# RWKV output normalisation moved into the chunk loop, and sample states updated from rows that TensorE repeats

### Which function is being tuned?

```python
# one step per token; the prompt runs it in chunks of 128, each of the 8 samples takes one step
sa = einsum('bhvk,bhk->bhv', S, a_t)                       # a_t = -kk, b_t = kk * a
S  = S * w_t[:, :, None, :] + sa[..., None] * b_t[:, :, None, :] + v_t[..., None] * k_t[:, :, None, :]
y  = einsum('bhvk,bhk->bhv', S, r_t)
...
mu  = mean(y, -1); var = mean(square(y - mu), -1)           # per head, 64 values
y   = (y - mu) * rsqrt(var + eps) * g
bonus = sum(rh * kh * rk, -1) * vh
ya  = (y + bonus) * gate
out = concatenate([ya, yb], -1) @ mix0_w_out                # output projection
```

### What was edited?

The sum, the centring, the squares and the variance of each chunk's output are taken chunk by chunk: for chunk `g - 1` in two pieces inside chunk `g`, for the last chunk behind the loop; squares are made by VectorE into a buffer of their own. The samples' step is rewritten: TensorE repeats each value row (and each `S a` row) over 64 rows by a product whose weights are one column read 64 times, VectorE multiplies the PSUM rows by the key factors and adds them to the state. The prompt's four output tiles stand between the samples' later steps. The turn-taking generators are gone: each engine has one fixed order. `ytok` moves to `slot[1]`, so `slot[0]` is loaded after the last chunk and `slot[1]` after `o3`.

```diff
-        rwkv_space = Space([r[0][:, r[2]:] for r in r0.free] + [slot[1][:, :]])
+        rwkv_space = Space([r[0][:, r[2]:] for r in r0.free] + [slot[0][:, :]])
-        ytok = slot[0][:, 0:4 * TP]...
+        ytok = slot[1][:, 0:4 * TP]...
+        def dve_chunk_norm(dve, h, g):
+            v = nc.vector
+            y = ytok[:, g, h].rearrange("p j (q n) -> p (j q) n", q=2)
+            k = slice(8 * g + 4 * h, 8 * g + 4 * h + 4)
+            dve.wait_ge(*rw[h]["dve"].at("y", g))
+            v.tensor_reduce(nsum[:, k], y, mybir.AxisListType.X, ALU.add).then_inc(*rn_c[h].step("sum"))
+            dve.wait_ge(*rn_c[h].at("sum", g))
+            v.scalar_tensor_tensor(y, bc(nsum[:, k], SUB), -1.0 / SUB, y, ALU.mult, ALU.add).then_inc(*rn_c[h].step("yc"))
+            yield
+            dve.wait_ge(*rn_c[h].at("yc", g))
...
+            v.tensor_tensor(ysq, y, y, ALU.mult).then_inc(*rn_c[h].step("sq"))
+            dve.wait_ge(*rn_c[h].at("sq", g))
+            v.tensor_reduce(nvar[:, k], ysq, mybir.AxisListType.X, ALU.add).then_inc(*rn_c[h].step("var"))
+            yield
         def dve_rwkv(dve):
...
                 for g in range(NG):
+                    centred = dve_chunk_norm(dve, h, g - 1) if g else iter(())
...
                     v.tensor_tensor(b.tp16, ps[:, Y:Y + 2, 0:256], b.tp8,
                                     ALU.add).then_inc(*rd.step("t16"))
                     yield
+                    next(centred, None)
                     yield
                     after(rp, "tt")
                     v.tensor_tensor(b.tt, ...).then_inc(*rd.step("tt"))
                     yield
+                    next(centred, None)
                     yield
...
+        def dve_rwkv1(dve):
+            v.tensor_tensor(xk, uas(4), bc(V("kk", 0, 4), NS), ALU.mult).then_inc(*sd.step("kkr"))
             for h in range(2):
+                for _ in dve_chunk_norm(dve, h, NG - 1):
+                    pass
+            after(sp_, "norm")
...
+            after(sp_, "v")
+            for j in range(4):
+                v.tensor_tensor(spread[:, j], by_s(j), bc(xkp[:, j, :], 64), ALU.mult).then_inc(*sd.step(f"v{j}"))
+            after(sp_, "bonus")
+            v.tensor_tensor(xbo, ps[:, 0, 32:64]..., uas(8), ALU.mult).then_inc(*sd.step("bon"))
             after(rn_a, "sd")
             v.reciprocal(nvar, nvar).then_inc(*rn_d.step("ri"))
             after(rn_d, "ri")
             for k in range(4):
+                v.tensor_tensor(y, y, f.unsqueeze(3).to_broadcast([P, NG, 2, SUB]), ALU.mult).then_inc(*rn_d.step(f"n{k}"))
+            dve.wait_ge(s_sst, 16)
+            after(sa, "w")
+            for j in range(4):
+                after(spj, "sa", j)
+                v.tensor_tensor(sst[:, j], sst[:, j], bc(xw[:, j, :], 64), ALU.mult).then_inc(*sdj.step("sw"))
+                after(sdj, "sw", j)
+                after(sd, f"v{j}")
+                v.tensor_tensor(sst[:, j], sst[:, j], spread[:, j], ALU.add).then_inc(*sdj.step("sv"))
+                after(sdj, "sv", j)
+                v.tensor_tensor(spread[:, j], by_s(j), bc(xb[:, j, :], 64), ALU.mult).then_inc(*sdj.step("u"))
+                after(sdj, "u", j)
+                v.tensor_tensor(sst[:, j], sst[:, j], spread[:, j], ALU.add).then_inc(*sdj.step("s"))
+            def prompt(k):
                 after(rn_p, f"t{k}")
...
                 v.scalar_tensor_tensor(yln[k % 2], ps[:, k, :], V("rln", k), bon_all[:, k, :], ALU.mult, ALU.add)
                 v.tensor_tensor(ua[:, k, 1:TP + 1], yln[k % 2], gg[:, k, 0:TP], ALU.mult).then_inc(*rn_d.step(f"o{k}"))
+            prompt(0)
+            prompt(1)
             after(sp2, "mean")
             v.tensor_tensor(xyc, xy, ps[:, 5, 0:32]..., ALU.subtract).then_inc(*sd2.step("yc"))
+            prompt(2)
...
+            prompt(3)

         def pe_rwkv1(pe):
...
+            for h in range(2):
+                pe.wait_ge(*rw[h]["dve"].at("y", NG - 1))
             after(sa, "sq")
+            pe.matmul(ps[:, 0, 0:32], C("ones64"), flat(xq), start=True, stop=True).then_inc(*sp_.step("norm"))
+            for j in range(4):
+                for b in range(NS):
+                    for r in halves:
+                        mm = pe.matmul(by_s(j)[r, b, :], uas(8)[r, j, b:b + 1].to_broadcast([64, 64]), C("ident64")[r], ...)
+            mm.then_inc(*sp_.step("v"))
             after(sd, "rkw")
+            pe.matmul(ps[:, 0, 32:64], C("ones64"), flat(xbo), ...).then_inc(*sp_.step("bonus"))
             pe.wait_ge(s_sst, 16)
             for j in range(4):
+                after(sd, f"v{j}")
+                for b in range(NS):
+                    for r in halves:
+                        mm = pe.matmul(by_s(j)[r, b, :], xan[r, j, b:b + 1].to_broadcast([64, 64]), sst[r, j, b, :], ...)
                 mm.then_inc(*spj.step("sa"))
+            after(sd, "bon")
+            for k in range(4):
+                pe.wait_ge(*rn_d.at(f"n{k}"))
+                for g in range(NG):
+                    mm = pe.transpose(ps[:, k, L * g:L * g + L], ytok[:, g, k // 2, k % 2, :], C("ident"))
+                mm.then_inc(*rn_p.step(f"t{k}"))
             for j in range(4):
+                after(sdj, "s", j)
                 for b in range(NS):
+                    for r in halves:
+                        mm = pe.matmul(ps[r, 4, NS * j + b:NS * j + b + 1], sst[r, j, b, :], ua[r, j, TP + 1 + b:TP + 2 + b], ...)
+                mm.then_inc(*spy.step("y"))
...
@@ sync
+            sp.dma_start(slot[0][:, :], dram["w"][w0]).then_inc(s_w[0], 16)
+            sp.wait_ge(*rn_d.at("o3"))
             sp.dma_start(slot[1][:, :], dram["w"][w0 + 1]).then_inc(s_w[1], 16)
-            sp.wait_ge(*rn_d.at("o3"))
-            sp.dma_start(slot[0][:, :], dram["w"][w0]).then_inc(s_w[0], 16)
```

More of the change, by code:

```diff
@@ L221, in program @@
         rb_t = sb("rb", T)
+        ysq_t = sb("y_squares", 4 * SUB)
         free = sb("free", 8 * T)
@@ L454, in program @@
         crow, nmrow, nmtrow = tmp[0], tmp[1], rt
-        rwkv_space = Space([r[0][:, r[2]:] for r in r0.free] + [slot[1][:, :]])
+        rwkv_space = Space([r[0][:, r[2]:] for r in r0.free] + [slot[0][:, :]])
         kkr = pjw[:, :].rearrange("p (j t) -> p j t", j=4)
-        ytok = slot[0][:, 0:4 * TP].rearrange("p (g h j n) -> p g h j n", g=NG, h=2, j=2)
-        bon_all = slot[0][:, 4 * TP:8 * TP].rearrange("p (j t) -> p j t", j=4)
+        ytok = slot[1][:, 0:4 * TP].rearrange("p (g h j n) -> p g h j n", g=NG, h=2, j=2)
+        bon_all = slot[1][:, 4 * TP:8 * TP].rearrange("p (j t) -> p j t", j=4)
         ksq = [sqr[1][:, 0:TP], free[:, 2 * T:2 * T + TP]]
-        ysq = pjw[:, :]
-        yln = [ysq[:, k * TP:k * TP + TP] for k in range(2)]
+        yln = [pjw[:, k * TP:k * TP + TP] for k in range(2)]
         class RwkvBuffers:
@@ L539, in in_rounds @@
                     next(parts[1])
+        rn_c = [Steps(sem(f"rwkv_norm_half{h}"), ["sum", "yc", "sq", "var"]) for h in range(2)]
+        ysq = ysq_t[:, :].rearrange("p (k n) -> p k n", n=SUB)
+        def dve_chunk_norm(dve, h, g):
[8 more added lines that the diff above has]
+            dve.wait_ge(*rn_c[h].at("yc", g))
+            if h:
+                dve.wait_ge(*rn_c[0].at("var", g))
+            elif g:
+                dve.wait_ge(*rn_c[1].at("var", g - 1))
+            v.tensor_tensor(ysq, y, y, ALU.mult).then_inc(*rn_c[h].step("sq"))
+            dve.wait_ge(*rn_c[h].at("sq", g))
+            v.tensor_reduce(nvar[:, k], ysq, mybir.AxisListType.X, ALU.add).then_inc(*rn_c[h].step("var"))
+            yield
         def dve_rwkv(dve):
@@ L892, in pe_rwkv @@
             in_rounds(half)
-        rn_d = Steps(sem("rwkv_norm_dve"), ["sum", "mean", "yc", "var", "ri", "yn", *[f"{x}{k}" for k in range(4) for x in "lo"]])
-        rn_a = Steps(sem("rwkv_norm_act"), ["sq", "sd"])
-        rn_p = Steps(sem("rwkv_norm_pe"), [f"t{k}" for k in range(4)])
-        def dve_rnorm(dve):
+        r1 = Space([pieces[0][:, 1024:], *pieces[1:]])
+        sst = r1.take(4, NS, 64)
+        spread = xg[:, 0:4, 0:TP].rearrange("p j (s n) -> p j s n", s=NS)
+        xk, xq, xn, xkk, xw, xa, xkp, xb, xan, xbo, xy, xyc, xr = [r1.take(4, NS) for _ in range(13)]
@@ new lines, in program @@
+        rs_sem = {k: sem(f"rwkv1_{k}") for k in ("pe", "dve", "act")}
+        sd = Steps(rs_sem["dve"], ["kkr", "floor", "a1", "ka", "kp", "rinv", "kk", "an", "b", "rk", "rkw",
+                                   "v0", "v1", "v2", "v3", "bon"])
+        sdj = Steps(sem("rwkv1_states"), ["sw", "sv", "u", "s"])
+        sd2 = Steps(sem("rwkv1_norm"), ["yc", "rinv2", "yn", "yl", "yg", "out"])
+        sa = Steps(rs_sem["act"], ["w", "sq", "norm", "y", "ysq", "ysd"])
+        sp_ = Steps(rs_sem["pe"], ["norm", "v", "bonus"])
@@ new lines, in program @@
+        spj = Steps(sem("rwkv1_spread"), ["sa"])
+        spy = Steps(sem("rwkv1_read"), ["y"])
+        sp2 = Steps(sem("rwkv1_means"), ["mean", "var"])
```

(165 more changed lines are left out.)

### What did one profiled run look like?

How to read it: one execution, slowest core, us unless ns; L and a number is a source line. 1 busy time by engine, 2 the same in 40 slices (tenths; PEclk the granted TensorE clock), 3 DMA queues, 4 the chain that set the end, 5 groups by cost and what they waited for, 6 DMA issues and landing times.

```text
span 2057.4 us, 39793 instructions
## 1 busy us (share of the span) xinstructions
PE 1927.8 (94%) x16927; PEld 1789.6 (87%) x16927; DVE 962.7 (47%) x1497; ACT 661.7 (32%) x910; POOL 71.4 (3%) x70
## 2 busy tenths in 40 slices
PE   7999898996889999999999989999999899999999
PEld 6988876884569999999899966667999799999988
DVE  5655644566125422432556555556631742244244
ACT  4332313332024322332341133345322432233222
POOL 0000002000010000001000000000001000000100
PEclk9999966997699999999999999999999999999999
DMA  5331110002212232333133335444232133333321
GB/s 192 95 113 42 39 44 2 3 4 74 105 62 70 89 90 90 91 93 112 51 120 94 90 116 193 186 184 156 92 92 82 62 92 92 92 93 91 88 97 63
DMA packets 44758, 186.88 MB, mean 91 GB/s; under 512 B 5480, under 2 KB 5992, under 8 KB 39272
## 3 DMA queue, kind: packets, MB, share of 16 engines
q1 hardware_dynamic: 44648, 185.27, 27.6%
HBM read 160.48 MB, written 24.77 MB: 90 GB/s over the span
## 4 chain that ended last, share of the span: by engine, by line
PE 86%; DVE 8%; ACT 2%; issue 2%; DMA 0%; DVEq 0%; SPq 0%; ACTq 0%; POOL 0%; POOLq 0%
PE ps L2218 53%; PE ps L2104 7%; PE ps L1761 3%; PE ps L335 3%; PE ps L746 3%; PE ps L2169 1%; DVE h_a L1992 1%; PE ps L2375 1%; PE ps L2179 1%; PE ps L2163 1%; PE ps L1786 1%; PE ps L353 1%; DVE free L425 1%; ACT w_high L2205 1%; PE ps L2159 1%
## 5 line engine op out<-in xcount | busy, mean ns | idle before, releaser
L2209 DVE TENSOR_TENSOR w_low<-slot,w_high 128x1024 fp32r<-128x1024 f32 x240 | 293.7, 1224 | 493.0 <-ACT w_high L2205 492.8
L2205 ACT ACTIVATE w_high<-slot 128x1024 fp32r<-128x1024 f32 x240 | 254.3, 1060 | 742.4 <-PE ps L2218 687.0
L2218 PE MATMUL ps<-x_high,w_high 128*128 128x260 f32 x1616 | 330.5, 286 | 6.4 <-issue 4.8
L2218 PE MATMUL ps<-x_high,w_low 128*128 128x260 f32 x1616 | 325.8, 283 | 0.0
L2218 PE MATMUL ps<-x_low,w_high 128*128 128x260 f32 x1616 | 325.6, 283 | 0.0
L2218 PE MATMUL ps<-hidden_high,w_high 128*128 128x260 f32 x1536 | 310.8, 283 | 0.1
L2218 PE MATMUL ps<-hidden_high,w_low 128*128 128x260 f32 x1536 | 309.5, 283 | 0.0
L2218 PE MATMUL ps<-hidden_low,w_high 128*128 128x260 f32 x1536 | 309.0, 283 | 0.0
L2218 PEld LDWEIGHTS ps<-x_high,w_high 128*128 128x128 f32 x1616 | 251.4, 189 | 9.2 <-issue 7.6
L2218 PEld LDWEIGHTS ps<-x_high,w_low 128*128 128x128 f32 x1616 | 249.5, 189 | 0.0
L2218 PEld LDWEIGHTS ps<-x_low,w_high 128*128 128x128 f32 x1616 | 249.1, 189 | 0.0
(11 more groups left out here) (554 smaller groups left out, 2514.3 us busy)
## 6 DMA issues: line engine op xcount, KB each, us to landing
slot<-in_w SPq DMA_DIRECT2D x240, 512.0 KB, 3.8
h_a<-in_rst SPq DMA_DIRECT2D x16, 1024.0 KB, 4.9
out_rst_o<-h_a SPq DMA_DIRECT2D x16, 1024.0 KB, 3.9
slot<-in_w SPq DMA_DIRECT2D x2, 2048.0 KB, 8.6
h_a<-in_x SPq DMA_DIRECT2D x4, 520.0 KB, 5.3
h_a<-in_x SPq DMA_DIRECT2D x1, 2080.0 KB, 8.0
out_y<-h_a SPq DMA_DIRECT2D x8, 260.0 KB
con<-in_con SPq DMA_DIRECT2D x1, 2062.0 KB, 15.5
```

The source lines that it names most:

```text
L2205: nc.scalar.activation(wh[c % 2], raw[c % 4], ACT.Copy).then_inc(s_wh, 1)
L2209: nc.vector.tensor_tensor(wl[c % 2], raw[c % 4], wh[c % 2].bitcast(F32), ALU.subtract).then_inc(s_wl, 1)
L2218: mm = pe.matmul(ps[:, 2 * par + hf, 0:HALF], w[c % 2][:, at], y(kt, hf), start=(start and kt == 0 and w is wh and y is x), stop=(stop and ...
```

### How long did it take before?

| what | before |
|---|---|
| median of three runs (lowest to highest) | 2063.67 us (2063.45 to 2065.5) |
| profiled execution: its time / its span | 2059.21 us / 2057.4 us |
| busy in the span: PE, DVE, ACT | 1927.8 us (94%), 962.7 us (47%), 661.7 us (32%) |
| 464 to 481 us, last chunk: PE, DVE, ACT busy, granted clock | 15.05, 6.58, 4.12 us, 1.00 |
| 481 to 490 us | 0.64, 6.14, 3.31 us, 0.53 |
| 490 to 500 us | 6.47, 7.02, 3.30 us, 0.57 |
| 512 to 530 us | 12.46, 7.72, 0.00 us, 0.50 |
| 530 to 538 us | 7.22, 0.23, 0.38 us, 0.50 |
| 542 to 546 us, first 4 us of the output projection | 4.00, 0.00, 0.00 us, 0.50 |
| 550 to 555 us | 5.00, 0.00, 1.10 us, 1.00 |
| one VectorE step on 128 x 32 in this stage | 0.18 to 0.19 us, a reciprocal 0.35 us |

### What was predicted before the run?

After the change VectorE was expected to limit the stage end to end; its 60.5 us would shrink by 30.5, less 1.2 for centring in the loop, net about 29 us: 2035 us, range 2029 to 2042.

### What happened to the run time?

Change in run time: -1.5%.

| what | before | after |
|---|---|---|
| median (lowest to highest) of 4 runs each | 2063.56 us (2059.5 to 2065.5) | 2030.06 us (2027.14 to 2033.05) |
| ratio of the times, 95% interval | | 0.9846, 0.9822 to 0.987 |
| profiled execution: its time / its span | 2059.21 / 2057.4 us | 2029.7 / 2027.9 us |
| busy in the span: PE, DVE, ACT | 1927.8, 962.7, 661.7 us | 1914.0, 966.7, 654.9 us |
| stage: start of the loop's last output tile to the projection's first matmul | 480.89 to 541.93: 61.0 us | 481.94 to 514.04: 32.1 us |

The kernel is faster by 33.5 us between the medians, and by 29.5 us between the two profiled spans; the interval of the ratio is 27 to 37 us, so both fit. VectorE is as busy over the span as before. It did not get less work, it waits less. The stage is read from one profiled execution of each kernel.

The account below looks back on a forecast made before the run.

Parts of the forecast that it names:

- four relays at half clock: Stage before the change: four state tiles, each a relay of TensorE and VectorE at half clock, about 8 us each.
- a bare tail of 10 us: Stage before the change, after the four state tiles: a tail of 10 us with every hop on the chain.
- set the pace from end to end: Stage after the change: VectorE expected to be the limit from end to end.
- Centring of the last chunk and the key steps: Start of the new stage: eight steps on 256 columns, 3.3 us, then small key steps, ending near 5.5 us.
- The repeated value rows: TensorE early in the new stage: 64 products, 2.1 us at full clock, 4.2 at half, done before the key steps end.
- The eight multiplications on 512 columns: VectorE after the key steps: four of PSUM rows, four normalising, about 0.62 us each; with two small steps, reach 11.3.
- Sixteen state steps: VectorE on the sample states: sixteen dependent steps of 0.67 us plus a gap, 11.2 us, ending at 22.5.
- The tail: From 22.5 to 29.8, projection at 30.0: three prompt tiles hide read-out, mean and variance; small steps and the fourth tile follow.
- the projection starts: End of the new stage: output projection would start at 30.0 us, 30.5 us saved.
- The centring in the loop: Earlier chunks' centring inside the chunk loop: about 1.7 us of work, some 0.4 us spilling over three times, 1.2 us added.
- The second weight slab: Its later load has four column tiles of the projection to hide in.
- The strongest way to the other side: Repeated-column products at 0.33 us each: 128 take 42 us instead of 8, kernel ends at 2069 us; slower given 0.02.

### Why was the prediction right, and which term was mis-sized?

The forecast was 2035 us, from 2029 to 2042; 2030.06 us were measured. The main cause is the new update of the sample states. With the old update put back alone, and everything else of the change kept, the kernel took 2050.05 us instead of 2030.06, and the stage between the chunk loop and the projection 53.8 us instead of 32.1; with the centring and the prompt's tiles put back behind instead, and the new update kept, the stage was 43.7 us where it had been 61.0. Two lesser parts, the engines' fixed order and the exchange of the weight slabs, were never undone by themselves; they stayed when the old update was put back, and all of the change but the update then gave back 7.3 us (61.0 to 53.8). The old update was a relay: product, two masks, products, sum, for each of four state tiles, 5.44 us at full clock and 7.94 at half, in which TensorE and VectorE waited for one another. The new one needs nothing from TensorE inside a tile that isn't there already: four VectorE steps of 0.69 us, 2.78 us a tile.

Step by step, from the first small key step (482.27 us after the change):

- The kernel before was read as four relays at half clock, about 8 us each, and a bare tail of 10 us. The first relay ran at full clock in 5.44 us (499.40 to 504.84), and the tail from the read-out to the projection was 11.6 us. The forecast of the stage is a sum of the new steps and does not use these two.
- VectorE was to set the pace from end to end: this holds from 490.17 us on. It is busy for 10.79 of 11.20 us on the states. Ahead of that it stands 2.55 us for TensorE, the one wait left in the stage.
- Centring of the last chunk and the key steps were to end at 5.5 us: they ended at 5.35 (487.62). The eight centring steps took 3.4 us for 3.3; eight sixths of the 2.29 us row, as the sum was worded, would be 3.1.
- **The repeated value rows were to be ready when the key steps end, at 4.2 us for 64 products at half clock. This term was mis-sized.** They took 6.61 us, until 7.85, and VectorE stood for 2.55 us. The price came from a row of the chain that shows 64 matmuls of 64x64 in 2.11 us; but the trace has two matmuls for each float32 product (the 64 of the program are x128 in it), so that row held 32 products, and 64 of them take 4.2 us at full clock; at half clock that would be 8.4, an estimate by the same row, and the 6.61 us lie below it because the clock rose before they ended. The other 64 products with repeated columns, at a granted clock of 1.00, took 3.95 us: here a column read 64 times as weights cost no more than 64 columns.
- The eight multiplications on 512 columns (four of PSUM rows, four that normalise) were to reach 11.3; eight times 0.62 and two small steps from 5.5 add up to 11.0. They reached 13.2, late by the 2 us of the step before.
- Sixteen state steps: 11.2 forecast, 11.1 measured (495.46 to 506.58). The Trainium skill gives the float32 add of two tensors on VectorE as (N + 151)/0.96 ns ("VectorE: DVE Perf Modes", in the section on the TRN2 errata), with 691 ns at 512 columns; at 256 columns an estimate by that formula is 424 ns. The trace agrees, with 0.69 us for the adds on 512 columns and 0.42 for the squares on 256.
- The tail, from 22.5 to 30.0, was to take 7.5 us: 7.46 (506.58 to 514.04). The tiles do hide the samples' waits; with all four tiles put behind the samples' last step the stage was 3.9 us longer.
- So the projection starts 31.8 us after the first key step, where 30.0 was said, 1.8 us later than forecast.
- The centring in the loop was to push a step of VectorE back by 0.4 us in three chunks, 1.2 us. The two chunks that can be compared at one clock grew by 0.23 and 0.24 us, and with only the prompt's tiles put back all three did, by 0.2 each, so it costs some 0.7; the step that had waited 1.25 us for TensorE starts 0.25 us later behind the one ahead. The whole loop took 1.0 us more (145.7 to 146.7), but its first chunk was 1.2 us shorter and its second 1.7 longer, at a granted clock of 0.87 for 0.85 and 0.96 for 1.00. With the centring put back behind the loop alone the stage grew by 7.6 us and the loop gave back 0.8, so it pays.
- The second weight slab had time to land behind the start of the projection: TensorE's work there goes through without a wait.

```profile
514.04 59.54 PE ps L336 x256
```

- That is the chain of waits after the change; the same row before is 58.76 us. The projection starts at half clock in both, and reached full clock some 6 us after its start where it had been some 4.5; the row is 0.8 us longer.

The projection starts 27.9 us earlier than before and ends 27.1 us earlier. The spans differ by 29.5; the further 2.4 us lie behind the projection, in stages that were not changed, and have not been traced to a cause. That the medians differ by 33.5 us and not by 29.5 is within the interval of the ratio. So the mechanism was right and the number in part lucky: the stage gave less than forecast, yet the time came out 5 us below the likeliest value, 1 us above the lower end of the range, by differences that lie outside the changed stage or between runs.

The strongest way to the other side was that products with repeated columns are slow, 0.33 us each. They took 0.06 us each at full clock and 0.10 in the slower case.

The update, the centring and the place of the tiles, undone one at a time, cost the stage 21.7, 7.6 and 3.9 us, 33.2 together, while the change as a whole gave back 28.9. The timelines show a reason why the old update is dearer in the new order: the kernel before ran three of the prompt's four tiles in the waits of the relay, and with the old update put back alone all four stand behind it. No kernel with the tiles back in those waits was run, so this is read and not tested.

### What carries over to other kernels?

Where two engines take turns over small tiles, the waits are the price, and more arithmetic on one engine can be the cheaper form: here four full-width VectorE steps of 0.69 us per tile replaced hand-overs that took 5.44 us at full clock and 7.94 at half. Put independent work where the other engine's answer is awaited, and read from the list of waits how much room there is. When pricing a float32 product from a trace, count the program's products and not the matmuls that the trace shows.

### What did the runs show of the hardware?

In the stage before, with gaps of some microseconds between products, TensorE's granted clock was 0.53, 0.60 and 0.50 in the three parts. After the change TensorE worked without a gap from 482.98 to 490.1 us, and the clock rose near the end of that; start and end, length, then the busy time of PE, PEld, DVE, ACT and POOL, the granted clock, DMA share and GB/s:

```profile
486.00:488.00 2.00, 2.00 (x44) 2.00 (x42) 1.45 (x9) 0.33 (x2) 0.00 (x0) 0.50 1.14 430
488.00:490.10 2.10, 2.10 (x51) 2.03 (x47) 0.00 (x0) 0.00 (x0) 0.00 (x0) 0.66 0.99 414
490.90:495.00 4.10, 3.99 (x129) 3.96 (x130) 4.07 (x9) 0.00 (x0) 0.00 (x0) 1.00 0.32 132
```

The 128 matmuls of the first batch (the repeated value rows) took 6.61 us, the 128 of the second (the repeated `S a` rows) 3.95. The clock, and not the operands, makes the difference: with the centring put back behind the loop the first batch reached full clock earlier and took 5.19 us, and the second began at a granted clock of 0.50 and took 6.10. From 500 to 514 us after the change the clock was back at 0.50; VectorE has no wait for TensorE in that stretch.
